# Eight slots for the Hyena spectra, cache loads on two signals and moved, and later turns in the first attention core of a four-layer transformer kernel

## What was changed

- The buffer of scaled spectra in the start stage (`hst`) has six slots instead of four.
- Ht has eight slots instead of two, placed over the LayerNorm buffer `xnb`; its first eight loads wait for the last transposes that read `xnb`.
- In the Hyena plan the products of unit 11 stand ahead of the guest's `fin` and `end`, and the two affine steps of a block come after the inverse of unit 9 instead of between F of unit 10 and I of unit 8.
- The output projection of Hyena uses eight PSUM banks instead of six, and the transposes for the MLP come one tile later.
- The cache loads: K and V tiles have a semaphore each, they are issued without a wait between the loads of one kind, and they stand ahead of another weight load: in the first attention the first K piece of the latents instead of the second half of Q's first block, in the second attention one Q piece later.
- In the first attention's latent core the turns come after tile 4 instead of 3, `oT` after tile 5 instead of 4, the second projection after tile 6, and its turn at the start of the next step.

```diff
@@ -252,6 +252,7 @@
     k.grow = sbuf(k, "grow", [2, 2, 512], F32)
+    xnb_at = k.cursor
     k.xnb = sbuf(k, "xnb", [128, 4, D], BF16)
@@ -343,7 +344,7 @@
     f.fbrow = sbuf(k, "fbrow", [128, 2, 512], F32)
-    f.hst = sbuf(k, "hst", [128, 4, 512], BF16)
+    f.hst = sbuf(k, "hst", [128, 6, 512], BF16)
     f.tcol = sbuf(k, "tcol", [128, 10], F32)
@@ -372,12 +373,12 @@
     h.ztok = sbuf(k, "ztok", [128, NT, 256], BF16)
-    h.Ht = sbuf(k, "Ht", [128, 2, 2, 256], BF16)
+    k.cursor = xnb_at
+    h.Ht = sbuf(k, "Ht", [128, 8, 2, 256], BF16)
     k.cursor = gate_at
...
 
-ALL6 = (0, 1, 2, 3, 4, 5)
 ALL7 = (0, 1, 2, 3, 4, 5, 6)
@@ -1106,9 +1107,9 @@
     act.wait_ge(*k.pe_did.at("spec", n, fch, mi))
-    if q >= 4:
-        act.wait_ge(*loaded(k, "Hout", q - 4))
-    act.activation(f.hst[:, q % 4, :], k.ps[:, b, :], AF.Copy, scale=1.0 / BLOCKS[n][0]).then_inc(*k.act_did.up("hst", q))
+    if q >= 6:
+        act.wait_ge(*loaded(k, "Hout", q - 6))
+    act.activation(f.hst[:, q % 6, :], k.ps[:, b, :], AF.Copy, scale=1.0 / BLOCKS[n][0]).then_inc(*k.act_did.up("hst", q))
     k.banks.leave(k.act_did, "spec", n, fch, mi)
@@ -1175,9 +1176,9 @@
     vec.wait_ge(*k.pe_did.at("spec", n, fch, mi))
-    if q >= 4:
-        vec.wait_ge(*loaded(k, "Hout", q - 4))
-    vec.scalar_tensor_tensor(f.hst[:, q % 4, :], k.ps[:, b, :], 1.0 / Ln, row, ALU.mult, ALU.add).then_inc(*k.vec_did.up("hst", q))
+    if q >= 6:
+        vec.wait_ge(*loaded(k, "Hout", q - 6))
+    vec.scalar_tensor_tensor(f.hst[:, q % 6, :], k.ps[:, b, :], 1.0 / Ln, row, ALU.mult, ALU.add).then_inc(*k.vec_did.up("hst", q))
     k.banks.leave(k.vec_did, "spec", n, fch, mi)
@@ -1241,7 +1242,7 @@
             sp.wait_ge(*(k.vec_did if mi == 0 else k.act_did).at("hst", q))
-            sp_store(k, d[f"H{Ln}"][b % 2, mi, fch * 128:(fch + 1) * 128, b // 2 * 512:(b // 2 + 1) * 512], f.hst[:, q % 4, :], "Hout", q)
+            sp_store(k, d[f"H{Ln}"][b % 2, mi, fch * 128:(fch + 1) * 128, b // 2 * 512:(b // 2 + 1) * 512], f.hst[:, q % 6, :], "Hout", q)
         elif item == ("ada", 5):
@@ -1307,17 +1308,16 @@
         for u in range(1, 9):
-            plan += [("F", o, cb, u + 2)]
-            if u == 8 and (o, cb) in GUESTS and n > 0 and n < 7:
-                plan += [("aff", 2 * n - 2), ("aff", 2 * n - 1)]
-            plan += [("I", o, cb, u)]
+            plan += [("F", o, cb, u + 2), ("I", o, cb, u)]
             if u == 7:
...
             plan += [("out", 0), ("og", 0)]
-        plan += guest(o, cb, 2) + [("F", o, cb, 11), ("I", o, cb, 9)]
+        plan += guest(o, cb, 2, ("F", o, cb, 11)) + [("I", o, cb, 9)]
+        if 0 < n < 7:
+            plan += [("aff", 2 * n - 2), ("aff", 2 * n - 1)]
         if last:
@@ -1464,12 +1464,12 @@
         for hf in range(2):
-            pe_out(k, hs, t, hf, lambda kc, t=t: h.zT[:, kc, t * 128:(t + 1) * 128], w["o", hf], (6 + hf,) if t == 2 else ALL6)
+            pe_out(k, hs, t, hf, lambda kc, t=t: h.zT[:, kc, t * 128:(t + 1) * 128], w["o", hf], (6 + hf,) if t == 2 else ALL8)
             if t == NT - 1:
                 k.pe_did.also("w", w["o", hf])
-        if t in (5, 9):
+        if t in (6, 10):
             for cp in range(4):
-                pe_tr(k, hs, 0 if t == 5 else 1, cp, ALL6)
+                pe_tr(k, hs, 0 if t == 6 else 1, cp, ALL8)
     k.pe_did.also("phase", n)
@@ -1634,7 +1634,7 @@
         vec.tensor_tensor(h.t32[:, n % 2, m, :].rearrange("p (m c) -> p m c", m=2), Z,
-                          h.Ht[:, n % 2, m, :].unsqueeze(1).broadcast_to([128, 2, 256]), ALU.mult).then_inc(*k.vec_did.up("P", o, cb, u))
+                          h.Ht[:, n % 8, m, :].unsqueeze(1).broadcast_to([128, 2, 256]), ALU.mult).then_inc(*k.vec_did.up("P", o, cb, u))
     k.vec_did.also("Ht", n)
@@ -1713,10 +1713,12 @@
             seq, f = UNITS[u]
-            if n_h >= 2:
-                sp.wait_ge(*k.vec_did.at("Ht", n_h - 2))
+            if n_h >= 8:
+                sp.wait_ge(*k.vec_did.at("Ht", n_h - 8))
+            else:
+                sp.wait_ge(*k.pe_did.at("tr", 6, 2, 3))
             src = d["H1024" if seq == "l" else "H256"]
-            sp_load(k, h.Ht[:, n_h % 2], src[o, :, f * 128:(f + 1) * 128, cb * 256:(cb + 1) * 256].rearrange("m f c -> f m c"), "Ht", n_h)
+            sp_load(k, h.Ht[:, n_h % 8], src[o, :, f * 128:(f + 1) * 128, cb * 256:(cb + 1) * 256].rearrange("m f c -> f m c"), "Ht", n_h)
             n_h += 1
@@ -1904,7 +1906,7 @@
             plan.append(("fin", "l", s))
-        elif s > 0 and at in (3, 4):
+        elif s > 0 and at in (3, 5):
             plan.append(("unit" if at == 3 else "oT", "l", s - 1))
@@ -1937,12 +1939,13 @@
         a, b = k1[2 + 2 * s], k1[3 + 2 * s]
-        fill[s, -1], fill[s, 3], fill[s, 5], fill[s, 8] = [a], [turn(a)], [b], [turn(b)]
+        fill[s, -1], fill[s, 4], fill[s, 6] = fill.get((s, -1), []) + [a], [turn(a)], [b]
+        fill[s + 1, -1] = [turn(b)]
     for m, a in enumerate(pt("q", 0, b2)):
-        fill[3 + m, -1], fill[3 + m, 3], fill[3 + m, 6] = [a], [turn(a)], [("tr", 1, 0, m)]
+        fill[3 + m, -1], fill[3 + m, 4], fill[3 + m, 7] = fill.get((3 + m, -1), []) + [a], [turn(a)], [("tr", 1, 0, m)]
     for m, a in enumerate(pt("q", 1, b2)):
-        fill[7 + m, -1], fill[7 + m, 3] = [a], [turn(a)]
-    places = ((8, 6), (9, 6), (10, 6), (11, -1), (11, 6), (12, -1), (12, 6), (13, -1))
+        fill[7 + m, -1], fill[7 + m, 4] = [a], [turn(a)]
+    places = ((8, 7), (9, 7), (10, 7), (11, -1), (11, 7), (12, -1), (12, 7), (13, -1))
     for m, place in enumerate(places):
@@ -2110,7 +2113,7 @@
     at = len(k.weights.pieces)
-    first_lat_q = ("pf", "q", 1, 0) if kind == "na" else ("pt", "q", 1, 0)
+    first_lat_q = {"da": ("pt", "k", 0, 0), "na": ("pf", "q", 1, 1), "gq": ("pt", "q", 1, 0)}[kind]
     if key == first_lat_q:
@@ -2316,7 +2319,7 @@
         return
-    pe.wait_ge(*k.cache_did.at("cv", i))
+    pe.wait_ge(*k.values_did.at("cv", i))
     if kind == "da":
@@ -2850,18 +2853,17 @@
     region_ready(k, pool, 1 + 2 * i)
+    pool.wait_ge(k.cache_did, k.cache_did.count)
     for j in range(2):
...
             for u in range(2):
-                pool.wait_ge(k.cache_did, k.cache_did.count)
                 pool.dma_start(out=a.ckst[:, j, :].rearrange("p (h u f) -> p h u f", h=4, u=2)[:, :, u, :],
...
         else:
-            pool.wait_ge(k.cache_did, k.cache_did.count)
             pool.dma_start(out=a.ckst[:, 2 * j:2 * j + 2, :], in_=d[f"ck_{kind}"][j * 128:(j + 1) * 128, :].rearrange("p (h n) -> p h n", h=2)).then_inc(*k.cache_did.up("ck", i))
+    pool.wait_ge(k.values_did, k.values_did.count)
     for j in range(2):
-        pool.wait_ge(k.cache_did, k.cache_did.count)
-        pool.dma_start(out=a.V[:, 8 + j, :, 0:a.dv], in_=d[f"cv_{kind}"][j * 128:(j + 1) * 128, :].rearrange("p (h f) -> p h f", h=a.nvh)).then_inc(*k.cache_did.up("cv", i))
+        pool.dma_start(out=a.V[:, 8 + j, :, 0:a.dv], in_=d[f"cv_{kind}"][j * 128:(j + 1) * 128, :].rearrange("p (h f) -> p h f", h=a.nvh)).then_inc(*k.values_did.up("cv", i))
 
@@ -2902,7 +2904,7 @@
     k.store_signals = [make_signal(k, f"store{j}", 16) for j in range(4)]
-    k.cache_did = make_signal(k, "cache", 16)
+    k.cache_did, k.values_did = make_signal(k, "cache", 16), make_signal(k, "cachev", 16)
     k.loads, k.n_loads, k.n_stores = {}, 0, 0
```

## The program it belongs to

```python
x: per core 1536 tokens (512 context, 1024 latent) of 1024 features
for i in range(4):                      # mixers: diff, neighbourhood, grouped-query attention, Hyena
    mod = silu(c) @ ada_w[i] + ada_b[i]                 # six rows of shift, scale, gate
    h = modulate(x, mod[0], mod[1])
    o = mixer_i(h)                                      # below
    x = layer_norm(ALPHA * x + mod[2] * o, ln_g[i, 0], ln_b[i, 0])
    f = square(relu(modulate(x, mod[3], mod[4]) @ mlp_w1[i])) @ mlp_w2[i]
    x = layer_norm(ALPHA * x + mod[5] * f, ln_g[i, 1], ln_b[i, 1])

def diff_attention(h, cache_k, cache_v):                # 8 heads of 2 x 64
    q, k, v = split(h @ w_qkv, 3)                       # latent q and k get axial_rope, k and v get the cache
    p1, p2 = softmax(q1 @ k1.T * scale), softmax(q2 @ k2.T * scale)
    return rms_norm((p1 - lam * p2) @ v, subln_g) * (1 - lam_init) @ w_o

def hyena(h):
    parts = split(centred_short_conv(h @ w_in, short_w, short_b), 3)
    z = parts[0]
    for o in range(2):                                  # freq_resp from a small filter network
        z = parts[o + 1] * (irfft(rfft(z, 2 * L) * freq_resp[o])[:L] + z * filter_bias[o])
    return z @ w_o
```

## The kernel as it stood

| | |
|---|---|
| measured, median of 3 runs | 3420.71 us (3414.67 to 3570.77) |
| the profiled execution, time / span of the slowest core | 3420.7 / 3419.7 us |
| spans of the 8 cores | 3387.5 to 3419.7 us |
| TensorE busy | 3096.6 us, 91% of the span |
| VectorE / ScalarE / GpSimd busy | 1776.7 (52%) / 1283.5 (38%) / 316.2 us (9%) |
| chain that ended last | PE 71%, DVE 10%, DMA 6%, ACT 6%, issue 6% |
| of it the line "DMA Ht<-Hscr" | 2% |
| Hyena units, 2640 to 3015 us | PE busy 319.8 of 375 us, granted clock 0.95 |

### Its profile

How to read it: one execution, slowest core, us unless ns; L and a number is a source line. 1 busy time by engine, 2 the same in 40 slices (tenths; PEclk the granted TensorE clock), 3 DMA queues, 4 the chain that set the end, 5 groups by cost and what they waited for, 6 DMA issues and landing times.

```text
span 3419.7 us, 50504 instructions; the slowest of 8 cores (3387.5 to 3419.7 us)
## 1 busy us (share of the span) xinstructions
PE 3096.6 (91%) x17956; PEld 1475.1 (43%) x18244; DVE 1776.7 (52%) x3014; ACT 1283.5 (38%) x1954; POOL 316.2 (9%) x399
## 2 busy tenths in 40 slices
PE   8997688889999898999998888999998988889997
PEld 2333345444444343344444322444445555444443
DVE  5554555656435233464356753453454656566338
ACT  4454238652024535630225698411241111134020
POOL 0000000000000000010000000000002333310000
PEclk9998799999999999999999999999999999999999
DMA  8868531037545865375546310555442121236131
GB/s 213 141 131 163 85 63 26 14 54 121 82 79 82 153 105 101 55 112 95 91 65 114 62 37 2 93 94 88 72 93 52 30 51 31 47 73 112 25 50 74
DMA packets 246648, 276.19 MB, mean 81 GB/s; under 512 B 14850, under 2 KB 224291, under 8 KB 246404
## 3 DMA queue, kind: packets, MB, share of 16 engines
q0 software_dynamic: 183600, 195.47, 37.5%
q1 hardware_dynamic: 62804, 77.48, 7.5%
HBM read 437.91 MB, written 26.28 MB: 136 GB/s over the span
## 4 chain that ended last, share of the span: by engine, by line
PE 71%; DVE 10%; DMA 6%; ACT 6%; issue 6%; POOL 0%; DVEq 0%; SPq 0%; ACTq 0%; POOLq 0%
PE psall L782 19%; PE psall L798 19%; PE psall L582 4%; PE psall L2143 3%; ACT PT L2487 3%; PE psall L1039 3%; PE psall L2236 2%; PE psall L1350 2%; PE psall L2130 2%; PE psall L1392 2%; PE psall L1415 2%; DMA Ht<-Hscr 2%; PE psall L1020 2%; PE psall L2277 2%; PE psall L2295 2%
## 5 line engine op out<-in xcount | busy, mean ns | idle before, releaser
L782 PE MATMUL psall<-hT,ring 128*128 128x512 bf16 x3009 | 663.2, 380 | 11.0 <-DVE x L678 5.6
L798 PE MATMUL psall<-ring,uT 128*128 128x512 bf16 x2996 | 662.8, 379 | 4.7 <-issue 0.8
L2487 ACT ACTIVATE PT<-psall 128x1024 bf16<-128x1024 f32 (+4 forms) x480 | 458.0, 1011 | 194.6 <-PE psall L2236 82.3
L834 ACT ACTIVATE r<-psall 128x512 f32<-128x512 f32 x384 | 228.3, 601 | 741.4 <-PE psall L782 696.9
L782 PEld LDWEIGHTS psall<-hT,ring 128*128 128x128 bf16 x3072 | 299.6, 98 | 368.0 <-issue 10.7
L798 PEld LDWEIGHTS psall<-ring,uT 128*128 128x128 bf16 x3072 | 298.8, 98 | 361.4 <-issue 4.5
L665 DVE TENSOR_TENSOR psall<-psall,gate_bc 128x512 f32<-128x512 f32 x288 | 195.8, 695 | 452.2 <-PE psall L798 373.6
L876 DVE TENSOR_TENSOR uT<-r 128x512 bf16<-128x512 f32 x352 | 236.4, 690 | 321.3 <-ACT r L834 321.3
L2143 PE MATMUL psall<-ring,hT 128*128 128x512 bf16 x1012 | 246.0, 392 | 29.9 <-DMA ring<-da_w_qkv 14.8
L2236 PE MATMUL psall<-qT,kT 64*128 64x512 bf16 (+4 forms) x896 | 173.0, 381 | 29.7 <-ACT PT L2487 18.5
L1636 DVE TENSOR_TENSOR t<-psall,Ht 128x512 f32<-128x512 f32 x192 | 122.1, 684 | 117.2 <-PE psall L1392 62.3
(11 more groups left out here) (216 smaller groups left out, 3762.2 us busy)
## 6 DMA issues: line engine op xcount, KB each, us to landing
ring<-mlp_w POOLq DMA_DIRECT2D x64, 1024.0 KB, 10.5
ring<-ada_w POOLq DMA_DIRECT2D x36, 1024.0 KB, 11.0
ring<-da_w_qkv POOLq DMA_DIRECT2D x14, 1024.0 KB, 14.2
ring<-na_w_qkv POOLq DMA_DIRECT2D x14, 1024.0 KB, 14.2
ada_ring<-ada_w POOLq DMA_DIRECT2D x12, 1024.0 KB, 12.7
tab<-na_tab POOLq DMA_DIRECT2D x16, 768.0 KB, 7.2
Ht<-Hscr SPq DMA_DIRECT2D x96, 128.0 KB
Hscr<-hst SPq DMA_DIRECT2D x80, 128.0 KB
```

The costliest lines, as they stand in the source:

```text
L782: m = pe.matmul(k.ps[:, b, :], lhsT=slot[:, kc, mb * 128:(mb + 1) * 128], rhs=k.hT[:, kc, tb * 512:(tb + 1) * 512], start=(kc == 0), stop= ...
L798: m = pe.matmul(k.ps[:, b, :], lhsT=k.uT[:, kq * 8 + kc, t * 128:(t + 1) * 128], rhs=slot[:, kc, :], start=(kq == 0 and kc == 0), stop=(kq ...
L834: act.activation(k.r32[:, r % 4, :], k.ps[:, b, :], AF.Relu).then_inc(*k.act_did.up("r", i, r))
L2487: act.activation(a.PT[:, pt_slot(run, n), :, 0:width], k.ps[:, p:p + 2, 0:width], AF.Exp, scale=0.125).then_inc(*k.act_did.up("P", i, run, n))
```

## Expected

TensorE bounds the kernel, so only its idle time and clock can be won. 35 + 15 + 6 + 16 + 7 = 79 us, plus 8 us clock, less 12 us returning waits, leaves about 75 us: 3345 us, range 3318 to 3388.

## Measured

Faster: a run takes 2.8% less time than it did.

The kernel after took 3373.17 us in the median of 4 runs (3321.15 to 3478.26), beside 3495.74 us before in the same comparison (3414.67 to 3860.88). Both medians hold runs in which the cores of one die ran several per cent slower, so here and in the experiments only runs and cores without that are compared. Their ratio is 0.9718, 95% interval 0.9676 to 0.976; times 3420.71 us that is 3324 us. The kernel is faster by 2.8%; the prediction was 3345 us, 2.2%.

The account below looks back on a forecast made before the run.

Parts of the forecast that it names:

- returning waits: Whole kernel: some removed waits come back as waits for GpSimd's sums or the single free bank, some 12 us.
- Waits in Hyena: Hyena: late spectrum tiles make TensorE wait 23.9 and 18.1 us for products; eight slots and moved steps win 35 us.
- The clock: Granted clock 0.82 from 285 to 415 us, 0.95 in Hyena units; less TensorE idleness gives back some 8 us.
- Affine steps: Hyena: moved affine steps and products shorten the rest of the waits, counted within the 35 us.
- Context part of the first attention: Serial cache loads hold the GpSimd queue; with caches behind the weight load, TensorE's 14.8 us wait goes, counted as 15.
- Second attention: Second attention: a similar TensorE wait of 8.5 us stands there, of which 6 us are counted.
- Latent core: First attention: turns one tile later hide most waits for rotated tiles (17.9 us) and finished outputs (14.7 us); 16 us.
- Start and output projection: The start's two further slots and the eight output banks give perhaps 7 us.
- The strongest rival: Product latency sets Hyena waits, attention waits return behind ScalarE's exponentials; some 10 us come, turns cost as much: 3425 us.

## Afterwards

### Why the prediction came out too high by a fifth of the gain

The main cause of the measured 2.8% is the Hyena stage: its units fell from 449.1 to 389.3 us, 60 of the 92 us that the stages give. There TensorE no longer waits for late spectrum tiles (with the eight slots alone the stage took 413.1 us) nor for a PSUM bank held by products that VectorE had put off (with the products of unit 11 ahead of the guest's convolution alone it took 427.8 us). The direction and the order of size were forecast (3345 us, against 3324 us by the ratio of the runs), but most terms were mis-sized, and the largest had a half wrong cause. Outside Hyena the forecast had 15 + 6 + 16 + 7 = 44 us less 12 us of returning waits, and the stages gave 32 us; that these agree is luck, since the start and the output projection came to nothing (7 us too high) while the second attention gave 4.7 us more than forecast. The 17 us by which the sum missed the stages are Hyena: 35 us of waits and at most 8 us of clock forecast, 60 us measured.

- **Waits in Hyena, forecast 35 us, measured 42 us of idle time on one core.** This step failed. The prediction counted two waits, 23.9 us ahead of the forward transforms and 18.1 us ahead of the token transposes, as passed on from late spectra and took off a part. Only the first came from the loads: with eight slots alone it fell to 3.4 us and the second stayed at 17.7 us. The second was an order on VectorE: the transposes of the next block's tokens share two PSUM banks with the forward transforms and waited until the products of unit 11, placed behind a convolution, had freed one. With those products ahead of it alone the wait was 1.1 us or less on every core. The slots alone gave 36.0 us, the new order alone 21.3 us, both with the clock's part. GpSimd's sums, where the prediction looked for returning waits, were waited for less: 6.5 instead of 10.5 us.
- **The clock, forecast 8 us in the whole kernel, measured 15.5 us in the Hyena units of one core alone.** This term was too small. Behind a late tile, after waits of 3.64 and 0.88 us, the granted clock was 0.56 over 6.4 us, so the eight matmuls of an inverse took 3.57 instead of 1.73 us. Over the stage the clock rose from 0.96 to 0.99 and the busy time of the same matmuls fell from 386.8 to 371.3 us. The Trainium skill, page "TensorE: Matmul & The Clock Gate", section "What's actually happening", says that the gate has two levels, 1.2 and 2.4 GHz, that the lower is the default and that activity releases it. The trace agrees: a mean of 0.56 behind the waits, and 1.00 over the 3.6 us after that stretch.
- **Affine steps, named with the 35 us as shortening the rest.** They gave nothing that the runs resolve: moving the products alone and moving both took 427.8 us each.
- **Context part of the first attention, forecast 15 us, measured 12.6.** The mechanism held: serial cache loads held the GpSimd queue while a weight load stood behind. The 14.8 us were the wait of the slowest core; on the eight cores it was 6.2 to 14.8 us, median 12.3. The reason given, the new place, was enough (with the moved, still serial loads the stage fell by 12.8 us), but not needed: taking out the waits at the old place gave 12.9 us. The three differ by less than this stage scatters between kernels that leave it alone (199.4 to 204.0 us).
- **Second attention, forecast 6 us, measured 10.7.** The wait for a weight, 8.5 us on the profiled core, went whole. Here the new place alone gave 2.9 us and the loads without waits between them 10.2 us. The Trainium skill, page "DMA: Bandwidth & Descriptors", section "Rules for kernel authors", advises, for overlapping a DMA with compute, to issue it early and to wait on its semaphore late. The waits between these independent loads went against that, and the runs agree with it: without them the second K load starts 0.6 us after the first instead of 15.0 us.
- **Latent core, forecast 16 us with returns kept apart, measured 9.1.** The two waits that the forecast counted fell by 16.4 us: for rotated tiles from 10.0 us to nothing, for outputs ahead of their transposes from 12.0 to 5.6 us. A third, for the sums ahead of the next values, fell from 9.6 to 6.5 us, and 11.2 us of waits for ScalarE's copies out of the single free bank came. The forecast had 12 us of returns in all and named the bank; they came here, and none came in Hyena. With the later turns alone the stage fell by 11.5 us.
- **Start and output projection, forecast 7 us, measured 0.** Six slots for the scaled spectra took VectorE's and ScalarE's waits for their stores from 32.7 to 18.2 us, but TensorE's own waits for the scaled spectra did not shrink (6.9 to 8.6 us on the eight cores before, 7.1 to 10.8 us after), and the stage took 276.0 and 275.9 us. The output projection with eight banks and later transposes took 2.8 us less, and the MLP behind it 2.8 us more: its first matmuls now stand behind a wait of 4.05 us instead of 1.54 us, and the same 64 take 16.8 us at a clock of 0.83 instead of 14.0 us at 1.00. None of these edits was run alone.

The strongest rival, that the products' latency sets the Hyena waits and the attention's gains return behind ScalarE's exponentials, would have ended at 3425 us. It failed: the waits for products fell from 42.0 to 3.4 us, and those for the exponentials ahead of the scores stayed (18.5 and 18.3 us). It was right in that one of the two Hyena waits did not come from the loads; but that one was a place in VectorE's order and could be moved.

What stays open: the idle 17.9 us that are left in the units were not pursued, and the last 7 us between the stages' sum (92 us) and the slowest cores (99.8 us) are scatter that these runs do not resolve.

### What to carry to other kernels

Price a wait of TensorE by its idle time and by what the clock takes from the matmuls behind it: in the Hyena units 42 us of idle time came with 15 us of busy time. Read a wait on all cores before pricing it, since the slowest core can hold the longest one. When a wait is charged to a slow engine's operation, ask for each wait apart whether its input came late or whether it stood behind other work in that engine's order; the two waits for the same product line here had different causes, and each needed its own edit. Independent loads in one issuing queue should not wait for one another, because whatever stands behind them waits as well: here a weight load was issued 14 us earlier without those waits.

### What the runs showed of the hardware that was not expected

- The lower clock outlasts the waits: after waits of 3.64 and 0.88 us, 6.4 us of nearly continuous matmuls had a mean granted clock of 0.56, and the 3.6 us behind them 1.00.
- A longer wait in a new place can cost more than its idle time. With the wait ahead of the last MLP at 4.05 instead of 1.54 us, its first 64 matmuls ran at 0.83 instead of 1.00 and took 2.8 us more, as much as the stage ahead had gained.
- Four cache loads queued within 3 us at 312 us did not visibly slow the weight load behind them: it was issued at 321.7 us and landed 23.0 us later, and TensorE waited for a weight on two of the eight cores only, 1.4 us at most. One after another, the first cache load alone had taken 19.3 us to land and the weight behind all four, issued at 335.9 us, 23.2 us.
